# Softmax weights split bank by bank, GpSimd subtractions in quarters, and new instruction orders in a decoder block on eight cores

**Profile.** One profiled execution on the slowest core, in us unless ns is written; L12 is line 12 of the kernel. 1 busy time (PEld: TensorE's weight loads), 2 busy tenths in 40 slices (PEclk: granted clock), 3 DMA queues, 4 the chain that ended last, 5 costly groups with the idle time before them and its releaser, 6 DMA issues.

```text
span 291.2 us, 4421 instructions; the slowest of 8 cores (287.4 to 291.2 us)
## 1 busy us (share of the span) xinstructions
PE 276.7 (95%) x1681; PEld 247.2 (85%) x1681; DVE 227.6 (78%) x291; ACT 196.2 (67%) x270; POOL 74.6 (26%) x104
## 2 busy tenths in 40 slices
PE   7999989999999999999899799999999999999991
PEld 7999969899999999988899798778888887777871
DVE  2789992667989898998772877899686878869764
ACT  3879942863334866837757958899776878776933
POOL 0000002023088888936005645000600000000000
PEclk9999998899999999999999689999999999999998
DMA  6999254044027102020548819469999999999901
GB/s 140 289 307 319 88 149 141 0 141 134 16 66 237 55 21 72 2 73 5 171 168 289 309 32 327 141 248 322 308 313 354 341 357 341 344 349 330 351 21 72
DMA packets 12021, 56.36 MB, mean 194 GB/s; under 512 B 1480, under 2 KB 2632, under 8 KB 7392
## 3 DMA queue, kind: packets, MB, share of 16 engines
q1 hardware_dynamic: 12000, 56.08, 58.1%
HBM read 55.55 MB, written 0.52 MB: 193 GB/s over the span
## 4 chain that ended last, share of the span: by engine, by line
PE 40%; DVE 20%; DMA 19%; ACT 12%; issue 5%; POOL 2%; SPq 1%; ACTq 0%; DVEq 0%; POOLq 0%
DMA raw_r<-in_w 10%; PE ps L1403 9%; PE ps L1404 9%; PE ps L1405 9%; DVE slot L1250 5%; PE ps L1502 4%; DMA raw_x<-in_w 4%; DMA x_raw<-in_xt 4%; PE ps L1617 3%; ACT slot L874 3%; ACT x L655 2%; DMA raw<-in_w_v 2%; DVE pt L1224 2%; ACT x_raw L630 2%; DVE sc L1101 2%
## 5 line engine op out<-in xcount | busy, mean ns | idle before, releaser
L1250 DVE TENSOR_TENSOR slot<-raw_r,slot 128x2048 fp32r<-128x2048 f32 (+1 forms) x19 | 42.6, 2244 | 9.6 <-ACT slot L874 9.6
L874 ACT ACTIVATE slot<-raw_r 128x2048 fp32r<-128x2048 f32 (+1 forms) x20 | 36.5, 1832 | 12.1 <-DMA raw_r<-in_w 12.1
L1403 PE MATMUL ps<-wv_hi,x 128*116 128x256 f32 (+1 forms) x144 | 41.7, 290 | 0.7 <-DVE x L1010 0.7
L1405 PE MATMUL ps<-wv_hi,x 128*116 128x256 f32 (+1 forms) x144 | 40.7, 283 | 0.0
L1404 PE MATMUL ps<-wv_lo,x 128*116 128x256 f32 (+1 forms) x144 | 40.6, 282 | 0.0
L1250 DVE TENSOR_TENSOR slot<-raw_x,slot 128x2048 fp32r<-128x2048 f32 (+1 forms) x15 | 32.0, 2146 | 5.5 <-ACT slot L874 5.4
L1403 PE MATMUL ps<-x,w_hi 128*128 128x348 f32 x96 | 31.6, 329 | 0.0
L874 ACT ACTIVATE slot<-raw_x 128x2048 fp32r<-128x2048 f32 (+1 forms) x15 | 26.8, 1797 | 6.4 <-DMA raw_x<-in_w 5.9
L1404 PE MATMUL ps<-x,w_hi 128*128 128x348 f32 x96 | 30.9, 322 | 0.0
L1405 PE MATMUL ps<-x,w_lo 128*128 128x348 f32 x96 | 30.8, 321 | 0.0
L1403 PE MATMUL ps<-slot,hn_hi 128*128 128x512 f32 x64 | 26.0, 406 | 1.2 <-DVE slot L1250 0.9
(11 more groups left out here) (216 smaller groups left out, 683.0 us busy)
## 6 DMA issues: line engine op xcount, KB each, us to landing
raw_r<-in_w SPq DMA_DIRECT2D x19, 1024.0 KB, 10.6
raw_x<-in_w SPq DMA_DIRECT2D x14, 1024.0 KB, 10.3
raw<-in_w SPq DMA_DIRECT2D x19, 512.0 KB, 3.9
direct<-in_w SPq DMA_DIRECT2D x3, 1024.0 KB, 7.2
x_raw<-in_xt SPq DMA_DIRECT2D x8, 290.0 KB, 11.7
x_raw<-in_xt SPq DMA_DIRECT2D x8, 232.0 KB, 7.9
raw<-in_w_v SPq DMA_DIRECT2D x4, 260.0 KB, 6.7
raw<-in_w_v SPq DMA_DIRECT2D x2, 520.0 KB, 9.2
```

The lines of the kernel that those rows point to most:

```text
L874: nc.scalar.activation(slot2[m % SLOT2][:, 0, c], source2(m)[:, c], ACT.Copy).then_inc(hi2_done, 1)
L1250: nc.vector.tensor_tensor(t[:, 1, c], source2(m)[:, c], t[:, 0, c].bitcast(F32), ALU.subtract).then_inc(lo2_done, 1)
L1403: nc.tensor.matmul(dst, stat[0], mov[0], start=first, stop=False)
L1405: return nc.tensor.matmul(dst, stat[1], mov[0], start=False, stop=last)
```

**Old kernel.**

- time, median of 3 runs: 292.8 us (292.54 to 293.36)
- the profiled execution's own time: 292.97 us
- its span on the slowest core: 291.2 us (others from 287.4 us)
- TensorE busy (matmul): 276.7 us, 95%
- VectorE busy: 227.6 us, 78%
- ScalarE busy: 196.2 us, 67%
- GpSimd busy: 74.6 us, 26%
- chain that ended last: PE 40%, DVE 20%, DMA 19%, ACT 12%, issue 5%
- high parts of the softmax weights (8 of them): 1132 ns each on ScalarE
- low parts of the softmax weights (8 of them): 1357 ns each on VectorE

**Computes.**

```python
hn = _rmsnorm(h, mix_norm_g[l])
proj = hn @ w_in[l]
q, k, v, f_logit, conf_a, conf_gate, sc_b, sc_c, sc_u = jnp.split(proj, splits, axis=-1)
...
s = jnp.einsum('bhqd,bhkd->bhqk', q_blk, k) * (HEAD_DIM ** -0.5)
s = s + c_q[..., :, None] - c_k[..., None, :]
s = jnp.where(q_pos[:, None] >= k_pos[None, :], s, -jnp.inf)
p = jax.nn.softmax(s, axis=-1)
attn = jnp.einsum('bhqk,bhkd->bhqd', p, v)
...
h = h + jnp.concatenate([attn, conf, sc], axis=-1) @ w_out[l]
hn = _rmsnorm(h, mlp_norm_g[l])
h = h + jnp.square(jax.nn.relu(hn @ w_mlp1[l])) @ w_mlp2[l]
```

**Patch.** The transposes of a head are ordered third bank first, and each bank signals by itself. ScalarE then writes the high part in three pieces of 384 columns, VectorE the low part in three pieces, and TensorE's nine products wait for their bank alone. GpSimd's subtractions are cut into pieces of 256 columns, with one signal after the last. One ring entry (17) goes from GpSimd to VectorE. Several instructions change places: on ScalarE the high part of output entry 0 and the weights of head 5 move ahead, that of entry 1 moves behind the exponentials of heads 6 and 7 and the weights of head 6; on VectorE the maxima of heads 6 and 7 and the low parts move.

```diff
+PT_BANKS = (2, 0, 1)
-POOL_RING = (6, 7, 14, 16, 17)
+POOL_RING = (6, 7, 14, 16)
+POOL_CUT = D // 4
@@ FILL
-        "k1c0", "k1c1", "k1c2", "k2c0", "k2c1", "lnt", "k2c2", "ot0", ...
+        "k1c0", "k1c1", "k1c2", "k2c0", "k2c1", "k2c2", "lnt", "ot0", ...
@@ GpSimd, split_lo2 (split_ring alike, over D columns)
-                nc.gpsimd.tensor_tensor(t[:, 1, :], source2(m), t[:, 0, :].bitcast(F32), ALU.subtract).then_inc(lo2_pool, 1)
+                for c0 in range(0, 2 * D, POOL_CUT):
+                    c = slice(c0, c0 + POOL_CUT)
+                    ins = nc.gpsimd.tensor_tensor(t[:, 1, c], source2(m)[:, c], t[:, 0, c].bitcast(F32), ALU.subtract)
+                ins.then_inc(lo2_pool, 1)
...
-            split_ring(SC_E[1, 1])
@@ ScalarE, weights_hi
-                act.wait_ge(t_done, hd + 1)
-                if hd:
-                    act.wait_ge(pv_done, hd)
-                nc.scalar.activation(pt[0:TW, 0, :].rearrange("p (b c) -> p b c", b=NC3), ps[0:TW, 3 * s:3 * s + 3, 0:3 * P],
-                                     ACT.Copy).then_inc(pthi_done, 1)
+                for n, b in enumerate(PT_BANKS):
+                    act.wait_ge(t_done, NC3 * hd + n + 1)
+                    if hd and n == 0:
+                        act.wait_ge(pv_done, hd)
+                    nc.scalar.activation(pt[0:TW, 0, 3 * P * b:3 * P * (b + 1)], ps[0:TW, 3 * (hd % 2) + b, 0:3 * P], ACT.Copy).then_inc(pthi_done, 1)
@@ ScalarE, order
+            key_hi(2, (1,))
             act.wait_ge(ln_step, 3)
...
-            key_hi(2, (1,))
             stream(15)
...
+            split_hi2(0)
             key_hi(3, (1,))
             key_again(6)
+            weights_hi(5)
             stream(17)
-            split_hi2(0)
-            weights_hi(5)
             normalized(1)
             key_hi(3, (2,))
             key_again(7)
             stream(18)
+            mixed_hi(1)
             exp(6)
-            mixed_hi(1)
-            split_hi2(1)
             exp(7)
             weights_hi(6)
+            split_hi2(1)
@@ VectorE, weights_lo
-                dve.wait_ge(pthi_done, hd + 1)
...
+                for n, b in enumerate(PT_BANKS):
+                    dve.wait_ge(pthi_done, NC3 * hd + n + 1)
+                    c = slice(3 * P * b, 3 * P * (b + 1))
+                    nc.vector.tensor_tensor(pt[0:TW, 1, c], ps[0:TW, 3 * (hd % 2) + b, 0:3 * P], pt[0:TW, 0, c].bitcast(F32),
+                                            ALU.subtract).then_inc(ptlo_done, 1)
@@ VectorE, order
-            norm_statistics()
             weights_lo(2)
+            key_evac(2, 2)
+            norm_statistics()
+            key_lo(2, (1,))
             layer_norm()
-            key_evac(2, 2)
-            key_lo(2, (1,))
             out_sum(2)
             stream(15)
             row_max(4)
+            weights_lo(3)
             mixed_lo(0)
             key_lo(2, (2,))
-            weights_lo(3)
...
             weights_lo(5)
-            row_max(6)
+            stream(17)
             short_evac(1, 0)
             key_lo(3, (2,))
             out_sum(5)
             stream(18)
             mixed_lo(1)
+            row_max(6)
+            row_max(7)
             short_lo(0)
-            row_max(7)
             short_evac(1, 1)
             short_evac(1, 2)
+            weights_lo(6)
             split_lo2(1)
-            weights_lo(6)
             split_lo2(2, slice(0, 1))
             out_sum(6)
@@ TensorE, transpose_weights and weigh
+                for b in PT_BANKS:
+                    for t in range(3 * b, 3 * b + 3):
+                        ins = nc.tensor.transpose(...)
+                    ins.then_inc(t_done, 1)
...
+                for n, b in enumerate(PT_BANKS):
+                    pe.wait_ge(ptlo_done, NC3 * hd + n + 1)
+                    for t in range(3 * b, 3 * b + 3):
+                        ins = nc.tensor.matmul(..., start=n == 0 and t == 3 * b, stop=n == NC3 - 1 and t == 3 * b + 2)
@@ TensorE, order
             transpose_weights(2)
+            keys(2, 2)
             conv_by_tokens()
-            keys(2, 2)
+            weigh(2)
             fold_out(0)
-            weigh(2)
```

More of the change, by code:

```diff
@@ L116 @@
 FILL = ["ssq", "q", "bc2", "qt", "conf00", "conf01", "bc0", "conf10", "conf11", "bc1", "sc00", "sc01", "k0c0", "k0c1", "k0c2", "sc02",
-        "k1c0", "k1c1", "k1c2", "k2c0", "k2c1", "lnt", "k2c2", "ot0", "k3c0", "lnb", "k3c1", "pw", "k3c2", "sc10", "ot1", "sc11", "sc12"]
+        "k1c0", "k1c1", "k1c2", "k2c0", "k2c1", "k2c2", "lnt", "ot0", "k3c0", "lnb", "k3c1", "pw", "k3c2", "sc10", "ot1", "sc11", "sc12"]
 BC = [2, 0, 1]
@@ L510, in _ @@
             load_2(7)
-            sp.wait_ge(t_done, HEADS)
+            sp.wait_ge(t_done, NC3 * HEADS)
             sp.dma_start(h[:, :], x_own).then_inc(s_h, 16)
@@ L551, in split_ring @@
                 pool.wait_ge(ring_hi, e + 1)
-                nc.gpsimd.tensor_tensor(w_lo[:, e % 2, :], raw[:, raw_slot(WV + e), 0:D], w_hi[:, e % 2, :].bitcast(F32),
-                                        ALU.subtract).then_inc(ring_lo_pool, 1)
+                for c0 in range(0, D, POOL_CUT):
+                    c = slice(c0, c0 + POOL_CUT)
+                    ins = nc.gpsimd.tensor_tensor(w_lo[:, e % 2, c], raw[:, raw_slot(WV + e), c], w_hi[:, e % 2, c].bitcast(F32), ALU.subtract)
+                ins.then_inc(ring_lo_pool, 1)
                 ring_split[0] += 1
@@ L778, in exp @@
                 if hd >= 2:
-                    act.wait_ge(t_done, hd - 1)
+                    act.wait_ge(t_done, NC3 * (hd - 1))
                 nc.scalar.activation(three_chunks(p32[:, s, :]), ps[:, 3 * s:3 * s + 3, 0:CH], ACT.Exp, bias=nmax[:, hd:hd + 1],
@@ L783, in weights_hi @@
             def weights_hi(hd):
-                s = hd % 2
-                act.wait_ge(t_done, hd + 1)
-                if hd:
-                    act.wait_ge(pv_done, hd)
-                nc.scalar.activation(pt[0:TW, 0, :].rearrange("p (b c) -> p b c", b=NC3), ps[0:TW, 3 * s:3 * s + 3, 0:3 * P],
-                                     ACT.Copy).then_inc(pthi_done, 1)
+                for n, b in enumerate(PT_BANKS):
[3 more added lines that the diff above has]
+                    nc.scalar.activation(pt[0:TW, 0, 3 * P * b:3 * P * (b + 1)], ps[0:TW, 3 * (hd % 2) + b, 0:3 * P], ACT.Copy).then_inc(pthi_done, 1)
             def normalized(p):
@@ L869, in split_hi2 @@
                 elif m == 3:
-                    act.wait_ge(t_done, HEADS)
+                    act.wait_ge(t_done, NC3 * HEADS)
                 elif m == 4:
@@ L1019, in _ @@
                     split_wv(k, 2, ring_lo)
+                if n == len(PIECES) - 1:
+                    stream(0)
                 if n > KT:
@@ L1029, in value_lo @@
                                                ALU.mult, ALU.subtract).then_inc(v_evac, 1)
-            stream(0)
+            stream(1)
             add_squares(5, 1)
-            stream(1)
             add_squares(6, 1)
@@ L1220, in weights_lo @@
             def weights_lo(hd):
-                s = hd % 2
-                dve.wait_ge(pthi_done, hd + 1)
-                view = "p (b c) -> p b c"
-                nc.vector.tensor_tensor(pt[0:TW, 1, :].rearrange(view, b=NC3), ps[0:TW, 3 * s:3 * s + 3, 0:3 * P],
-                                        pt[0:TW, 0, :].bitcast(F32).rearrange(view, b=NC3), ALU.subtract).then_inc(ptlo_done, 1)
+                for n, b in enumerate(PT_BANKS):
[3 more added lines that the diff above has]
+                                            ALU.subtract).then_inc(ptlo_done, 1)
             def out_sum(hd):
@@ L1274, in _ @@
             key_lo(2, (0,))
+            weights_lo(2)
+            key_evac(2, 2)
             norm_statistics()
-            weights_lo(2)
+            key_lo(2, (1,))
             layer_norm()
-            key_evac(2, 2)
-            key_lo(2, (1,))
             out_sum(2)
@@ L1607, in transpose_weights @@
                 pe.wait_ge(exp_done, hd + 1)
-                for t in range(NT):
-                    ins = nc.tensor.transpose(ps[0:TW, 3 * s + t // 3, P * (t % 3):P * (t % 3 + 1)], p32[:, s, TW * t:TW * (t + 1)], ident)
-                ins.then_inc(t_done, 1)
+                for b in PT_BANKS:
+                    for t in range(3 * b, 3 * b + 3):
+                        ins = nc.tensor.transpose(ps[0:TW, 3 * s + b, P * (t % 3):P * (t % 3 + 1)], p32[:, s, TW * t:TW * (t + 1)], ident)
+                    ins.then_inc(t_done, 1)
             def weigh(hd):
                 s = hd % 2
-                pe.wait_ge(ptlo_done, hd + 1)
-                for t in range(NT):
-                    ins = nc.tensor.matmul(ps[:, 3 * s + NC3 - 1, 0:2 * P], v_sp[0:TW, t, hd, :, :].rearrange("p a d -> p (a d)"), pt[0:TW, :, P * t:P * (t + 1)], start=t == 0, stop=t == NT - 1)
+                for n, b in enumerate(PT_BANKS):
+                    pe.wait_ge(ptlo_done, NC3 * hd + n + 1)
+                    for t in range(3 * b, 3 * b + 3):
```

(2 more changed lines are left out.)

**Outcome.** Faster: a run takes 0.72% less time than it did.

The changed kernel takes 291.41 us (median of 4 runs, 291.12 to 291.62), beside 292.89 us of the kernel before on the same chip: 1.5 us less by the medians. The ratio of the two is 0.9928 with a 95% interval of 0.9906 to 0.995, that is 2.1 us less (1.5 to 2.8). On a second chip the same kernel came to 0.9958 (0.9936 to 0.998). The profiled execution took 291.62 us.

The account below looks back on a forecast made before the run. Bounds: the attention's engine hand-overs, worst at head 5 (some 5 us), then the loads waiting on its last low part. With 1.5 to 2 us reaching that part, about 1.6 us less: 291.2 us, between 288.4 and 293.9 us.

Parts of the forecast that it names:

- the banks: Attention heads: three high pieces about 1.4 us for 1.10, three low about 1.5 for 1.36; weights about 1 us earlier.
- the wait of head 5 and the clock: ScalarE's 1.90 us entry before head 5's weights; 160 to 175 us: TensorE idle 1.8 us, clock 0.77 worth 3.45 us.
- how much reaches the loads: Of some 5 us in the attention, 1.5 to 2 us reach the low part at 182.10 us that releases the first waiting load.
- the end moves as far as that load moves: After the attention, loads run 184.41 to 266.62 us; the end moves only as far as the first of them.
- entry 0 delays the scores of head 6 by about 1 us: In the attention, moving output entry 0 forward on ScalarE holds back head 6's scores by about 1 us, against the gain.
- the added fixed costs take what they save: In the heads before head 5, where VectorE is mostly busy, the added fixed costs cancel the saving there.
- The rival: Head 6's delay and entry 1's wait empty TensorE, clock falls, VectorE adds 0.2 us a head: about 294.3 us; slower, chance 0.22.

**Why the prediction was right, and where it was wrong.**

The changed kernel took 1.5 us less than the one before (291.41 and 292.89 us), and the prediction was 1.6 us less. By the ratio it was 2.1 us less on this chip and 1.2 us on another. The total was met by luck: two errors cancelled, and the main cause of the measured outcome is in none of the prediction's terms.

**The main cause.** Cutting GpSimd's subtractions in pieces of 256 columns decided both halves of the outcome. Early, it made the new orders work: with the new orders and whole subtractions the kernel was slower than before, at 294.88 us beside 293.73 us (a ratio of 1.0053); with the same orders and GpSimd's entries of the attention in pieces it took 290.53 us beside 294.32 us (0.9863). Late, it took about half of that back, or more: with only entry 11, the one in the MLP, made whole again, the changed kernel took 289.25 us beside 293.73 us, a ratio of 0.9865 where the change itself reads 0.9928 on one chip and 0.9958 on another.

The traces say the same of the attention. This is the time from the exponential of head 0 to the first load that waits for a buffer, in one execution of each kernel, on the mean of its 8 cores:

| kernel | us |
|---|---|
| before | 76.3 |
| banks alone | 76.2 |
| pieces alone | 74.6 |
| new orders alone | 78.3 |
| new orders, and pieces in the attention alone | 73.0 |
| the same with the banks | 72.7 |
| the change | 72.8 |

The orders alone lengthen the attention, the pieces alone shorten it, and both together shorten it most.

**How the pieces work.** VectorE and GpSimd hold each other up when both subtract with their inputs in SBUF. With GpSimd's one instruction of 4.51 us running, a low part of the keys on VectorE that takes 0.51 us alone took 4.61 us and ended 0.36 us after GpSimd. With pieces it took 0.84 us. A VectorE subtraction that reads PSUM was not held up: it took 0.69 us in the middle of a GpSimd subtraction of 5.01 us and 0.68 us without one. In the MLP the roles turn: eight pieces, of which most took 0.74 us and the longest 2.78 us, needed 7.66 us on the slowest core and 12.23 us on another, where one instruction needed 5.0 us. Two things are in that: eight pieces without hindrance would be 8 x 0.74 = 5.9 us, and between two pieces VectorE's subtractions of 2.28 us get in first. Where one of them ran in full between the pieces, on five cores, the eight took 7.64 to 8.04 us; where two did, 9.74 and 10.10 us; where three did, 12.23 us.

The Trainium skill has the rule in "SBUF — State Buffer", section "Who interferes with whom": a VectorE instruction with two inputs in SBUF contends with a GpSimd one that reads SBUF, and the later of the two is blocked until the first is done. The traces agree: 4.61 us behind a whole subtraction, 0.84 us behind a piece.

**Right: the wait of head 5 and the clock.** The prediction said that head 5's weights stood behind a 1.90 us entry on ScalarE and that this cost 1.8 us of idle TensorE and 3.45 us of clock between 160 and 175 us. After the change VectorE's 3.84 us of idle time ahead of these weights is gone, and the clock in that stretch is 1.00 on all 8 cores, where it had been 0.77 to 0.89 on five. TensorE still idles 1.85 us there, for other waits (0.9 us for the attention output's rows, 0.6 us for its low part); of the 1.8 us before, only 0.7 us had been a wait for the low part of these weights. The 3.45 us count the clock over the whole stretch; over the 13.20 us that TensorE was busy it is 0.23 x 13.20 = 3.0 us. The clock was not the whole gain, though: three cores had run at 1.00 before and still sent their first buffer-bound load 1.7 to 3.8 us earlier. That head 5's wait made the clock fall was not tried by itself, since no kernel moved these weights alone. One reading of the change was off, too: the weights don't go ahead of output entry 0, as the prediction had it. Both move forward, the entry first (151.66 us on the slowest core, the weights at 154.96 us).

**Mis-sized: how much reaches the loads.** The prediction let 1.5 to 2 us of 5 us reach the low part that releases the first buffer-bound load, because entry 1 now comes late on ScalarE and no longer fills the wait for the maximum of head 7. The load left 3.8 us earlier (182.3 to 178.5 us on the mean of the cores). What the prediction had wrong is that this wait stays between the two heads. In the kernel before ScalarE sat idle 3.19 us for it on the slowest core. The new orders put VectorE's maxima of heads 6 and 7 side by side: the idle time now stands ahead of head 6 (3.06 us), and the exponential of head 7 follows that of head 6 by 1.2 us and no longer by 5.6 us. That is where the gain comes through: on the mean of the cores the exponential of head 5 starts 2.3 us earlier than before, that of head 6 only 0.3 us and that of head 7 4.8 us. The gap is 1.2 us in every kernel with the new orders and 5.0 or 5.3 us with the pieces or the banks alone; which single move closed it was not tried.

**Wrong: the end moves as far as that load moves.** The load moved by 3.8 us and the end by 1.5 us (2.1 us by the ratio). Behind the load GpSimd's pieces of entry 11 made TensorE wait 1.3 to 5.4 us on every core. The prediction treated the subtractions of the MLP as untouched, though the diff changes the helper that makes both of them. Where that wait was taken away and the banks stayed, the step did hold: the load 4.2 us earlier, the kernel 4.0 us shorter. With the new orders and the early pieces but no banks the load left 2.5 us earlier and the kernel was 4.0 us shorter too, so it isn't exact.

**Nearly right: entry 0 delays the scores of head 6 by about 1 us.** TensorE waited 1.3 us for these keys on the slowest core, 0.2 or 0.4 us on two others, and not at all on the rest. With the new orders and whole subtractions it was 3.4 to 4.4 us on every core, and that the pieces took this away the prediction missed.

**Nearly right in size, with hardly an effect: the banks.** Three high pieces took 1.22 us in place of 1.10 us (predicted 1.4; three pieces of its 0.49 us are 1.5) and three low ones 1.49 us in place of 1.36 us (predicted 1.5), and the low part begins 0.51 us behind the high one. A head's last weights are done 2.00 us after ScalarE begins on them, in place of 2.50 us: 0.5 us earlier, not the 1 us of the prediction. The banks alone took 293.17 us beside 293.73 us, a ratio of 0.9978 with an interval of 0.9951 to 1.0005; the prediction's "the added fixed costs take what they save" holds within that. With the new orders and the early pieces in place they shorten the attention by 0.3 us in the table above (73.0 to 72.7 us); the times leave room for 1.6 us either way.

**The rival.** The prediction's way to a slower kernel was that the delay before head 6 and the wait behind entry 1 empty TensorE and its clock falls. The first half is what the orders alone showed (a wait of 4.4 us, a clock of 0.77 from 155 to 160 us, 294.88 us), though by GpSimd and not by ScalarE's 1 us.

**What to carry to other kernels.**

Where two engines hold each other up, cutting the long instruction moved the wait from one to the other here: cut where the engine that is let through is the one others wait for, and leave the instruction whole where its own end is what others wait for. When a helper is changed, list all its calls by stage and price each; here one of two calls gained and the other lost. And measure the parts of a change in pairs, not only one by one: by the ratios the orders alone cost 1.6 us, the pieces alone 0.8 us (not clear of zero), and the orders with the early pieces gained 4.0 us.

**What was not expected of the hardware.**

VectorE's hold-up is almost the whole of GpSimd's instruction, not a shared rate: a 0.51 us subtraction took 4.58 to 4.62 us on all 8 cores when it began just after a GpSimd subtraction of 4.5 us. And the same eight pieces took 7.64 to 12.23 us on the 8 cores of one execution; as one instruction they took 4.63 to 5.03 us in the kernel before. The spread goes with the number of VectorE's subtractions of 2.28 us that ran in full between the pieces: one on the five cores with 7.64 to 8.04 us, two on those with 9.74 and 10.10 us, three on the one with 12.23 us. Each adds some 2.1 us to the 5.9 us of the pieces alone.
